# Hybrid decoder trunk: the second half of the token mixer in another order, and FFN weights ahead of stores

**Profiler page.** The page is one execution under the profiler, slowest core; times in us unless marked ns, Lnnn a source line. Parts: engine busy times, 40 slices in busy tenths (PEclk is TensorE's granted clock), DMA queues, the critical chain, the costliest instruction groups (busy, mean ns, idle before and its releaser), DMA issues.

```text
span 1422.1 us, 23199 instructions
## 1 busy us (share of the span) xinstructions
PE 1351.7 (95%) x10138; PEld 1247.3 (88%) x10138; DVE 682.1 (48%) x726; ACT 561.7 (39%) x704; POOL 76.8 (5%) x97
## 2 busy tenths in 40 slices
PE   5999999999989799999999999999998889999997
PEld 3899999969868499999978999999798678999996
DVE  3434344357873544344354344443677654444433
ACT  4423333353533623334254333333534455333331
POOL 0000000000440000000000000000016000000000
PEclk8999999999989899999999999999999899999999
DMA  9875556373216565547474564556541322444440
GB/s 362 318 253 183 204 204 251 131 262 133 104 62 228 212 212 198 207 139 267 151 271 150 206 211 146 196 208 224 187 139 41 110 103 106 147 147 147 171 155 38
DMA packets 50380, 255.53 MB, mean 180 GB/s; under 512 B 7023, under 2 KB 12015, under 8 KB 30063
## 3 DMA queue, kind: packets, MB, share of 16 engines
q1 hardware_dynamic: 50110, 253.08, 49.9%
q0 software_dynamic: 176, 1.09, 0.2%
HBM read 249.26 MB, written 4.89 MB: 179 GB/s over the span
## 4 chain that ended last, share of the span: by engine, by line
PE 90%; ACT 3%; issue 2%; DMA 2%; SPq 2%; DVE 2%; DVEq 0%; ACTq 0%
PE PS L495 26%; PE PS L497 25%; PE PS L496 25%; PE PS L507 4%; PE PS L545 2%; DMA z<-in_ada 1%; ACT hmh L995 1%; ACT sq L995 1%; PE PS L674 1%; PE PS L693 1%; PE PS L716 1%; PE PS L878 1%; SPq L475 1%; DMA raw<-in_w_in 0%; PE PS L776 0%
## 5 line engine op out<-in xcount | busy, mean ns | idle before, releaser
L495 PE MATMUL PS<-hmh,WHI 128*128 128x320 f32 x1856 | 581.3, 313 | 19.1 <-DVE hml L1287 13.2
L496 PE MATMUL PS<-hml,WHI 128*128 128x320 f32 x1856 | 573.7, 309 | 0.0
L497 PE MATMUL PS<-hmh,WLO 128*128 128x320 f32 x1856 | 573.6, 309 | 0.0
L1238 DVE TENSOR_TENSOR WLO<-raw,WHI 128x2048 fp32r<-128x2048 f32 (+1 forms) x148 | 365.6, 2470 | 404.3 <-ACT WHI L963 404.3
L963 ACT ACTIVATE WHI<-raw 128x2048 fp32r<-128x2048 f32 (+1 forms) x148 | 303.8, 2053 | 370.7 <-PE PS L497 362.6
L495 PEld LDWEIGHTS PS<-hmh,WHI 128*128 128x128 f32 x1856 | 350.0, 189 | 52.5 <-issue 43.5
L496 PEld LDWEIGHTS PS<-hml,WHI 128*128 128x128 f32 x1856 | 350.3, 189 | 0.3
L497 PEld LDWEIGHTS PS<-hmh,WLO 128*128 128x128 f32 x1856 | 350.3, 189 | 0.0
L495 PE MATMUL PS<-hhl,WHI 128*128 128x320 f32 x704 | 216.6, 308 | 0.0
L496 PE MATMUL PS<-hhl,WHI 128*128 128x320 f32 x704 | 216.5, 308 | 0.0
L497 PE MATMUL PS<-hhl,WLO 128*128 128x320 f32 x704 | 216.5, 308 | 0.0
(11 more groups left out here) (235 smaller groups left out, 869.4 us busy)
## 6 DMA issues: line engine op xcount, KB each, us to landing
raw<-in_w_in SPq DMA_DIRECT2D x88, 1024.0 KB, 4.8
raw<-in_w_out SPq DMA_DIRECT2D x32, 1408.0 KB, 6.0
stage<-in_ada_w SPq DMA_DIRECT2D x66, 512.0 KB, 7.8
ada<-in_ada_w SPq DMA_DIRECT2D x62, 512.0 KB, 4.6
raw<-in_m_in SPq DMA_DIRECT2D x20, 1024.0 KB, 4.8
raw<-in_m_out SPq DMA_DIRECT2D x8, 1024.0 KB, 4.8
z<-in_ada SPq DMA_DIRECT2D x3, 1024.0 KB, 14.1
big<-in_ada SPq DMA_DIRECT2D x2, 1024.0 KB, 20.0
```

What stands on the lines that cost most here:

```text
L495: mm(out, hi, rhi, start=first, stop=False)
L496: mm(out, hi, rlo, start=False, stop=False)
L497: return mm(out, lo, rhi, start=False, stop=last)
L1238: tt(WLO[:, slot, 0:width], raw[:, slot, 0:width], WHI[:, slot, 0:width].bitcast(F32), ALU.subtract).then_inc(s_lo[slot], 1)
```

**Starting point.**

| what | value |
|---|---|
| median of 3 runs | 1420.46 us (1420.1 to 1426.29) |
| the profiled execution's own time | 1423.85 us |
| its span in the trace | 1422.1 us |
| TensorE (PE) busy | 1351.7 us, 95% |
| VectorE (DVE) busy | 682.1 us, 48% |
| ScalarE (ACT) busy | 561.7 us, 39% |
| GpSimd (POOL) busy | 76.8 us, 5% |
| share of TensorE in the chain that ended last | 90% |
| mean DMA rate | 180 GB/s |

**Computes.**

```python
def mixer(h, pos0, kv_prev, S0, conv_prev, lb, w_in, w_out, sinks, gnorm, cw):
    z = h @ w_in
    qa, ka, va, qh, fh, ih, gh, bc, cc, hc = jnp.split(z, np.cumsum(sizes)[:-1].tolist(), axis=-1)
    ...
    q = rope(qa.reshape(B, T, N_HEADS, HEAD_DIM), pos)
    k = rope(ka.reshape(B, T, N_KV_HEADS, HEAD_DIM), pos)
    o_attn, new_k, new_v = window_attention(q, k, v, pos0, sinks, kv_prev)
    ...
    o_hg, S_new = hgrn2_chunked(qh..., logf, ih..., S0.astype(F32))
    o_hg = rms_norm(o_hg, gnorm).reshape(B, T, D_HG).astype(h.dtype) * jax.nn.silu(gh)
    y_conv, conv_new = short_conv(cc * hc, conv_prev, cw)
    y_conv = bc * y_conv
    out = jnp.concatenate([o_attn, o_hg, y_conv], axis=-1) @ w_out
    return out, new_k, new_v, S_new, conv_new

def layer(x, c, pos0, kv_prev, S0, conv_prev, lb, p):
    ...
    x = residual(x, swiglu(modulate(x, 0), f_in[0], f_out[0]), 0, FFN_RES_WEIGHT)
    mix, new_k, new_v, S_new, conv_new = mixer(modulate(x, 1), ...)
    x = residual(x, mix, 1, 1.0)
    x = residual(x, swiglu(modulate(x, 2), f_in[1], f_out[1]), 2, FFN_RES_WEIGHT)
```

**Change tried.** In the second half of the mixer TensorE does the state update first, then the transposes of the cached attention weights, the chunk states, the cached states, and the rest in parts (`blocks`, `cached`) that take turns with the norm sums; the values of both blocks now come before the half projection. PSUM banks are assigned anew. ScalarE's and VectorE's steps are ordered to match, VectorE splits the weights of the second slot last, and two multiplications move from VectorE to GpSimd. In layer 0 the two requests for the first FFN weights go in among the five condition pieces, ahead of the stores. Removed lines of TensorE and ScalarE are left out below.

```diff
@@ -401,7 +401,8 @@
                         for p in {2: (7, 4, 9), 3: (6,), 4: (8,)}.get(it, (it + 5,)):
                             piece(p)
                 else:
-                    both(0)
+                    if n != 2:
+                        both(0)
                     if n == 2:
                         sp.wait_ge(s_used[1], l * ITS + OFF_MO + IT_MO + 1)
                         for p in range(AT_OUT + 5, AT_OUT + len(OUT_GAP)):
@@ -454,11 +455,16 @@
                 out_weights(0)
                 sp.wait_ge(ev["sc0"], l + 1)
                 out_weights(1)
+                first_in = l * ITS + OFF_F1I
                 if l == 0:
                     sp.wait_ge(ev["mixl"], 4 * (l + 1))
-                    for p in range(AT_OUT, AT_OUT + 5):
+                    for p in range(AT_OUT, AT_OUT + 3):
                         piece(p)
+                    weights(first_in, 0, WIN_[(l * 2 + 1) * 2 * IT_IN], W_IN)
+                    for p in range(AT_OUT + 3, AT_OUT + 5):
+                        piece(p)
+                    weights(first_in, 1, WIN_[(l * 2 + 1) * 2 * IT_IN + 1], W_IN)
                 sp.wait_ge(ev["cv"], l + 1)
                 sp.wait_ge(ev["vt"], l + 1)
@@ -755,6 +761,26 @@
                         last = mm(PS[:, n, t * P:(t + 1) * P], z[rows, Z_A + t, 0:P], z[rows, Z_K, 0:P],
                                   start=True, stop=True)
                 last.then_inc(ev["sc0"], 1)
+                pe.wait_ge(ev["vm"], l + 1)
+                pe.wait_ge(ev["dsr"], l + 1)
+                hold(pe)
+                for a in (0, 1):
+                    for e in (0, 1):
+                        h = 2 * a + e
+                        last = mm(PS[64 * e:64 * e + 64, 2 + a, :], ktok[0:64, 2, 64 * h:64 * h + 64],
+                                  vm[:, h].rearrange("p b v -> p (b v)"), start=True, stop=True)
+                last.then_inc(ev["dsm"], 1)
+                pe.wait_ge(ev["sexn"], 2 * (l + 1))
+                pe.wait_ge(ev["un"], 6 * (l + 1))
+                hold(pe)
+                for n in (0, 1):
+                    for g in (0, 1):
+                        c0 = (2 * n + g) * P
+                        nc.tensor.transpose(PS[:, 7, c0:c0 + P], SS[n][:, g, 0:WIN], ident)
+                        last = nc.tensor.transpose(PS[0:64, 6, c0:c0 + P], SS[n][:, g, WIN:192], ident)
+                last.then_inc(ev["pt"], 1)
                 pe.wait_ge(ev["ebq"], l + 1)
                 pe.wait_ge(ev["dss"], l + 1)
                 hold(pe)
@@ -766,90 +792,82 @@
                                   eb[:, a * T + c * CH:a * T + (c + 1) * CH], start=False, stop=True,
                                   skip_group_check=True)
                 last.then_inc(ev["ob"], 1)
...
+                pe.wait_ge(ev["pnd"], l + 1)
                 hold(pe)
                 for a in (0, 1):
                     for b in range(NB):
                         for e in (0, 1):
                             rows = slice(64 * e, 64 * e + 64)
                             col = a * T + TP + TS * b
...
+                            at = a * 64 + TS * b
+                            last = mm(PS[rows, 6, at:at + TS], s0[rows, a, b, :],
                                       eb[rows, col:col + TS], start=True, stop=True)
                 last.then_inc(ev["obk"], 1)
...
+                def blocks(n, bank):
+                    pe.wait_ge(ev["ssd"], 2 * l + n + 1)
+                    hold(pe)
+                    for kb in (0, 1):
+                        for t in range(NG):
+                            last = nc.tensor.transpose(PS[:, bank + kb, t * P:(t + 1) * P],
+                                                       SC1[n][:, t // 2, t % 2, kb * P:(kb + 1) * P], ident)
+                    last.then_inc(ev["pt"], 1)
+                def cached(n):
                     rows = slice(64 * n, 64 * n + 64)
                     mm(PS[rows, 6, 0:256], va[0:64, 2, rows], PN[:, 256 * n:256 * (n + 1)], start=True, stop=True)
                     for b in range(NB):
                         c0 = (b // 4) * P + 32 * (b % 4)
                         last = mm(PS[rows, 6, c0:c0 + 32], vc[:, b, rows], PC[:, 256 * n + c0:256 * n + c0 + 32],
                                   start=False, stop=True, skip_group_check=True)
...
+                    return last
+                pe.wait_ge(ev["scd"], 2 * (l + 1))
+                blocks(0, 0)
+                pe.wait_ge(ev["ptd"], 4 * l + 1)
+                pe.wait_ge(ev["oev"], 2 * (l + 1))
+                hold(pe)
+                cached(0)
+                pe.wait_ge(ev["osq"], l + 1)
+                for a in (0, 1):
+                    last = mm(PS[:, 4 + a, 0:T], bd, z[:, Z_I + a, :], start=True, stop=True)
+                last.then_inc(ev["ost"], 1)
+                cached(1).then_inc(ev["pv"], 1)
+                pe.wait_ge(ev["s0n"], l + 1)
+                blocks(1, 2)
                 pe.wait_ge(ev["exn"], l + 1)
...
+                pe.wait_ge(ev["orr"], l + 1)
                 for n in (0, 1):
                     for t in range(NG):
...
+                        last = nc.tensor.transpose(PS[:, 4 + n, t * P:(t + 1) * P], SC0[:, NG * n + t, 0:P], ident)
                 last.then_inc(ev["pt"], 1)
...
+                pe.wait_ge(ev["ptd"], 4 * l + 3)
+                pe.wait_ge(ev["mixl"], 4 * l + 2)
+                hold(pe)
+                for n in (0, 1):
+                    for kb in (0, 1):
+                        last = mm(PS[64 * n:64 * n + 64, 6, :], va[:, kb, 64 * n:64 * n + 64], PT[:, 2 * n + kb, :],
+                                  start=(kb == 0), stop=(kb == 1))
+                last.then_inc(ev["pv"], 1)
+                pe.wait_ge(ev["ptd"], 4 * l + 4)
+                hold(pe)
+                for n in (0, 1):
+                    last = mm(PS[64 * n:64 * n + 64, 7, :], va[:, 0, 64 * n:64 * n + 64], PT0[:, n, :],
+                              start=True, stop=True)
+                last.then_inc(ev["pv"], 1)
                 split_ready(0, l * ITS + OFF_MO)
...
+                pe.wait_ge(ev["mixl"], 4 * l + 3)
                 hold(pe)
                 for t in (0, 1):
                     for k in range(4, KT):
                         mm3(PS[:, t, 0:T], 0, k * 256 + t * P, hmh[:, k, :], hml[:, k, :], k == 4, False)
@@ -1099,45 +1117,45 @@
                 act.wait_ge(ev["sex"], l + 1)
                 exps([SS[n][:, g, :] for n in (0, 1) for g in (0, 1)], 16).then_inc(ev["exd"], 1)
+                act.wait_ge(ev["cv"], l + 1)
+                a_(hmh[:, 6:8, :], z[:, Z_CC:Z_CC + 2, :], ACT.Copy).then_inc(ev["cst"], 1)
                 for n in (0, 1):
                     act.wait_ge(ev["ex"], 3 * l + n + 1)
                     exps([SC1[n][:, t // 2, t % 2, :] for t in range(4)], 8 + 4 * n).then_inc(ev["exd"], 1)
...
+                act.wait_ge(ev["pt"], 4 * l + 1)
+                a_(PN, PS[0:64, 6, :], ACT.Copy).then_inc(ev["pnd"], 1)
+                a_(PC, PS[:, 7, :], ACT.Copy).then_inc(ev["ptd"], 1)
                 act.wait_ge(ev["ob"], l + 1)
                 o4 = z[:, Z_Q:Z_Q + 2, :].rearrange("p a (c t) -> p a c t", t=CH)
                 a_(o4[:, :, 0:5:2, :], PS[:, 4, 0:6 * CH].rearrange("p (a c t) -> p a c t", a=2, c=3), ACT.Copy)
                 a_(o4[:, :, 1:4:2, :], PS[:, 5, 0:4 * CH].rearrange("p (a c t) -> p a c t", a=2, c=2),
                    ACT.Copy).then_inc(ev["oev"], 1)
+                act.wait_ge(ev["ex"], 3 * l + 3)
+                exps([SC0[:, h, :] for h in range(4)], 0)
                 act.wait_ge(ev["oev"], 2 * (l + 1))
                 a_(z[:, Z_I:Z_I + 2, :], z[:, Z_Q:Z_Q + 2, :], ACT.Square).then_inc(ev["osq"], 1)
                 exps([SC0[:, h, :] for h in range(4, 8)], 4).then_inc(ev["exd"], 1)
...
                 act.wait_ge(ev["ost"], l + 1)
                 ch.link(a_(z[:, Z_I:Z_I + 2, :], PS[:, 4:6, 0:T], ACT.Ln, bias=EPS, scale=1.0 / HD))
                 a_(z[:, Z_I:Z_I + 2, :], z[:, Z_I:Z_I + 2, :], ACT.Exp, scale=-0.5).then_inc(ev["orr"], 1)
...
+                act.wait_ge(ev["pt"], 4 * l + 2)
+                a_(PT[:, 0:2, :], PS[:, 0:2, :], ACT.Copy).then_inc(ev["ptd"], 1)
                 act.wait_ge(ev["pv"], 3 * l + 1)
                 for a in range(4):
                     last = a_(hmh[:, a, TP:T].rearrange("p (b t) -> p b t", t=TS),
                               PS[:, 6, 0:256].rearrange("p (b a t) -> p a b t", a=4, t=TS)[:, a], ACT.Copy)
                 last.then_inc(ev["pvd"], 1)
...
+                act.wait_ge(ev["pt"], 4 * l + 3)
+                a_(PT[:, 2:4, :], PS[:, 2:4, :], ACT.Copy).then_inc(ev["ptd"], 1)
+                act.wait_ge(ev["pt"], 4 * l + 4)
+                a_(PT0, PS[:, 4:6, :], ACT.Copy).then_inc(ev["ptd"], 1)
                 act.wait_ge(ev["og"], l + 1)
                 a_(hmh[:, 4:6, :], z[:, Z_Q:Z_Q + 2, :], ACT.Copy).then_inc(ev["oh"], 1)
...
+                for blk, bank in ((1, 6), (0, 7)):
+                    act.wait_ge(ev["pv"], 3 * l + 3 - blk)
```

(113 more changed lines are left out.)

**Forecast.** TensorE was taken as busy nearly all the time outside the mixer. Savings of 6.5 us per layer, twice 13, plus 5.5 for layer 0's FFN weights sum to 18.5, so 1402 us, range 1395 to 1411.

**Outcome.** Change in run time: -1.1%.

| kernel | median us | ratio to before, 95% interval |
|---|---|---|
| before (beside this run) | 1423.38 | 1 |
| changed | 1408.2 (1407.08 to 1409.16) | 0.9894 [0.9874, 0.9914] |

One of the four executions of the kernel before took 2201.82 us and is left out of the ratio. The changed kernel is 1.1% faster, about 15 us by the ratio and 12 to 18 by its interval. The profiled execution took 1408.88 us, its span in the trace is 1407.1 us; before it was 1422.1 us, so the two traces also differ by 15.0 us.

The account below looks back on a forecast made before the run.

Parts of the forecast that it names:

- Waits filled: Second half of the mixer: other work fills TensorE's four waits (6.9 us in layer 0), saving 5 us in each layer.
- small new waits: Mixer: chunk states come about 1 us later, and values wait for VectorE's low parts, perhaps 1 us.
- Clock: From the last scores to the output projection's end: 1.5 us more saved per layer where the clock stays high.
- forecast 6.5: Saving per layer from the last scores to the output projection's end: 5 us of waits plus 1.5 for the clock.
- Weights: Layer 0's output projection: FFN weights asked for after three condition pieces should land in time, saving 5.5 us.
- Later requests for the second slot: Projection: the slot's next weights are asked for about 10 us later, but needed only after some 14 us of projection.
- GpSimd's two multiplications with slack: Mixer: GpSimd takes two multiplications with slack; in the slower case they stall TensorE 4 us per layer.

Follow-up runs that it names:

- wide readout: The changed kernel, but each product that reads the cached states takes all 64 columns instead of its own sequence's 8; 1401.66 us, ratio 0.9838.

**Why the prediction was right, and which term was mis-sized.**

The prediction said faster, 1402 us with a range of 1395 to 1411; 1408.2 us were measured, inside it, with the gain 15 us (12 to 18) where 18.5 were forecast. The main cause of the measured gain is twofold. The new order took away nearly all the time in which TensorE had nothing to do in the second half of the mixer, 6.8 us down to 0.3 in layer 0 and 6.0 down to 0.4 in layer 1, and 2.9 us of that were given back in each layer because TensorE ran longer at 1.2 GHz. The earlier requests took away a wait of 5.4 us for FFN weights in layer 0.

- **Waits filled, 5 us per layer.** It said that the state update, the transposes and the values would stand where TensorE waited 1.8, 2.5, 1.5 and part of 1.1 us. This was right and even cautious: idle time between the last scores and the attention part of the projection fell by 6.5 us in layer 0 and 5.6 in layer 1. The small new waits that it feared, 1 us for the chunk states and 1 us for VectorE's low parts, came to 0.3 and nothing.
- **Clock, 1.5 us more per layer.** This is the step that failed, by size and by sign: "1.5 more where the clock stays high". TensorE's busy time in that stretch of layer 0 rose from 23.48 to 26.36 us with the granted clock going from 0.83 to 0.74, so the mixer gained 3.6 and 2.7 us in the two layers and not 6.5. The forecast in effect took the low clock for a result of the waits. But after the change TensorE had no wait over 0.3 us, and the clock still fell to 1.2 GHz for over 13 us. What brings it down in the new order is the reading of the cached states, 32 products of only 8 columns. When each of them took all 64 columns, the kernel ran at 2.4 GHz through this stretch in both layers and took 1401.7 instead of 1408.2 us, with more arithmetic; when seven eighths of them were left out it took 1396.3 us, again without a fall.
- **How the 2.9 us come about.** Formerly 2.5 us of the 10.2 at 1.2 GHz were a wait, which costs the same at either clock. The new order filled it with work that ran at half speed, and the low stretch was 3.4 us longer, 13.65 us. Half of 2.5 and half of 3.4 make 2.95, an estimate that fits the 2.88 measured. Why it was 3.4 us longer stays open: with the same order and the requests put back behind the stores it was 6.8 us in layer 0 and 17.1 in layer 1, so part of the 2.9 may be this spread.
- **Would the forecast have held at a steady clock?** With the wide products on both sides the stretch went from 28.21 and 28.56 to 22.47 and 21.82 us, 5.7 and 6.7 per layer around the forecast 6.5. But the old order still showed a fall of the clock, of 3.4 us in each layer instead of 10.2, and its time cannot be told from that of the kernel before (ratio 0.9998 [0.9974, 1.0022]). With the old order and only the requests moved, the clock fell 0.1 us after the sparse products had begun, so something ahead of them was the cause; TensorE had just waited 1.8 us. Sparse products alone therefore do not tell all; the old order's waits bear on the clock too. How the two combine stays open.
- **Weights, 5.5 us.** It said that layer 0's projection was 5.7 us longer than layer 1's because of weights behind pieces and stores. The rest of the projection went from 30.28 to 24.64 us, 5.6. With only the requests moved the kernel took 1414.3 us (ratio 0.9933 [0.9907, 0.9958]). A further 1.8 us lay in the norms behind it, where the clock went from 0.85 to 1.00; this was not in the sum.
- **Later requests for the second slot, no cost.** TensorE did not wait for these weights in the changed kernel. With the new order alone, the requests left behind the stores, the wait for the FFN weights grew from 5.4 to 7.5 us. The trace shows where: the first FFN weights were asked for 21.1 us after the start of the attention part of the projection (449.78 less 428.65) instead of 18.8 before (457.25 less 438.41). A likely reason is that the late request for projection weights stands right ahead of the condition pieces in the same queue; that was not tried by itself.
- **GpSimd's two multiplications with slack.** The changed kernel shows no wait of TensorE for them. Instructions of VectorE beside them got slower, as told below; TensorE's waits do not show it.

The Trainium skill, "TensorE: Matmul & The Clock Gate", section "What's actually happening", says that the clock has two states set by how busy TensorE has been. By that rule, the traces agree on the two levels (0.50 and 1.00), and they add that the clock of a TensorE that the trace shows busy nearly all the time (7.32 of 7.66 us ahead of the fall) can still fall when its products have few columns. The same page, section "Part 4: PE-mode transpose", says that transposes do not count as busy in the same way. That would make them a rival cause. The transposes of attention weights stayed when the changed kernel's readout products were widened or mostly left out, and the clock did not fall there (1.00 in both layers), so they are not enough by themselves; whether they make the low stretch longer once it has begun, no run shows.

The two traces' 15.0 us add up as 6.3 in the second half of the mixer, 5.6 in the rest of layer 0's projection, 1.8 behind it, 0.1 in layer 1's projection, and about 1.1 net elsewhere. Of that, 1.3 us were there before the small products of layer 0's mixer began (at 386.9 and 385.6 us), ahead of anything that was changed. The other kernels' traces begin them between 383.2 and 384.7 us, so up to 3.7 us of a difference between two traces can come from ahead of the change.

**What to carry to other kernels.**

Before a filled wait is counted as gained, look at TensorE's clock in the same stretch: a wait inside a stretch at 1.2 GHz costs its own length and no more, while the work that replaces it may run at half speed. A run of products with few columns can be the reason for the low clock, and giving them more columns may cost next to nothing (2.04 against 1.97 us here) and keep the rest of the stretch at full speed. The version tried here overwrote seven of the eight sequences' readouts, so it shows the price and not yet a usable kernel. In a queue shared by weights, prefetches and stores, compare the same stage in a layer with and without the prefetches: the difference in length (here 5.6 us) was the price of the order in the queue within that stage, and another 1.8 us stood in the next one, where the clock was low behind the wait.

**What the runs showed of the hardware that was not expected.**

Columns cost almost nothing in these short float32 products: 64 instructions with 8 columns took 1.97 us as a group, with 64 columns 2.04 us, both at 2.4 GHz.

The clock's low stretch has no fixed length for the same products in the same order: at TensorE's reading of the states it lasted 13.65 us in both layers of the changed kernel, and 6.8 and 17.1 us in the two layers with only the FFN requests put back.

VectorE and GpSimd slow each other where they now run side by side. Beside GpSimd's multiplication of attention weights, one of the two that moved, VectorE's six chunk-state steps took 2.59 us instead of 1.92. VectorE's multiplication of 1024 columns took 1.76 instead of 1.23 us, and GpSimd's decay of the states beside it 3.02 instead of 2.04; here no work moved, but the new order lets the two meet. The timelines of the changed kernel, VectorE, then GpSimd:

```profile
406.78 2.59 DVE L1551 SCALAR_TENSOR_TENSOR raw<-raw,dec 128x128 f32<-128x128 f32 x6
413.41 1.76 DVE L1574 TENSOR_TENSOR split<-split,den 128x1024 f32<-128x1024 f32 x1
```

```profile
405.76 1.89 POOL L1784 TENSOR_TENSOR split<-split,den 128x1024 f32<-128x1024 f32 x1 [0.33 <-DVE den L1545]
413.05 3.02 POOL L1789 TENSOR_TENSOR s<-s,dec 128x512 f32<-128x512 f32 x2 [5.39 <-PE PS L803]
```

With the wide readout the slowed decay (3.04 us) stood in the chain that TensorE waited for, so there the meeting of the two was no longer free.

The Trainium skill, "GPSIMD Engine Reference", section "8. Key points", says that GpSimd shares its SBUF interfaces with VectorE and that VectorE's instructions with two SBUF inputs contend with it; by that rule, the trace agrees (1.76 against 1.23 us).

One kernel's times spread with its mean clock: thirteen executions of the kernel before ran from 1417.39 us at a mean clock of 0.983 to 1427.49 us at 0.973. A gain of a few microseconds is therefore read better from the stretch it acts on than from one time.
